# Moving the rope's rotation matmuls behind the score and transpose matmuls in a differential attention loop

### What does this kernel compute?

```python
q = apply_rope(q.reshape(B, L, N_ATTN_HEADS, 2, HEAD_DIM), cos, sin)   # t * c + rotate_half(t) * s
k = apply_rope(k.reshape(B, L, N_ATTN_HEADS, 2, HEAD_DIM), cos, sin)
...
s = jnp.einsum('bqhcd,bkhcd->bhcqk', q_blk, k).astype(jnp.float32) * scale
s = jnp.where(mask, s, -jnp.inf)
p = jax.nn.softmax(s, axis=-1)
a = p[:, :, 0] - lam * p[:, :, 1]
return jnp.einsum('bhqk,bkhe->bqhe', a.astype(v.dtype), v)
...
z = layer_norm(z, ln_g, ln_b)        # of the convolution's output, its sums are made in the same phase
```

### What was edited?

In TensorE's loop over units, the rotation of chunk u + 3 is issued behind the scores of unit u + 2 and behind the transposes of unit u, where it was issued ahead of both. The instructions, their operands and their waits stay the same, and so do the programs of the other engines.

```diff
                 conv_mean_rows()
                 f = 0
                 for u in range(UNITS1):
-                    if 1 <= u <= 4:
-                        rotated(u + 3)
                     if u + 2 < UNITS1:
                         scores(u + 2)
                     differences_turned(u)
-                    if u == 6:
+                    if 1 <= u <= 4:
+                        rotated(u + 3)
+                    elif u == 6:
                         conv_square_rows()
                     elif u >= 11:
                         out_fill(f)
```

### What does the profiler show before the change?

The page is one execution under the profiler, slowest core; times in us unless marked ns, Lnnn a source line. Parts: engine busy times, 40 slices in busy tenths (PEclk is TensorE's granted clock), DMA queues, the critical chain, the costliest instruction groups (busy, mean ns, idle before and its releaser), DMA issues.

```text
span 2769.7 us, 47625 instructions
## 1 busy us (share of the span) xinstructions
PE 2612.4 (94%) x18775; PEld 2332.7 (84%) x18775; DVE 1164.5 (42%) x2027; ACT 966.3 (35%) x1715; POOL 1325.2 (48%) x790
## 2 busy tenths in 40 slices
PE   8979999999997999999899799899999989999999
PEld 7957999999984999999778687688877767788887
DVE  6874421225677532022667553201566622230210
ACT  4344322224435332222456212232555552321221
POOL 4762765667574466566734310122211155564562
PEclk9998999999998999999999898899999999999999
DMA  5210222223220122222223000221111142223222
GB/s 157 77 46 16 92 87 80 92 80 102 79 77 16 46 92 80 96 90 70 89 67 117 2 2 2 91 76 60 55 47 47 47 144 92 76 91 106 92 91 76
DMA packets 175677, 203.93 MB, mean 74 GB/s; under 512 B 6435, under 2 KB 160646, under 8 KB 175254
## 3 DMA queue, kind: packets, MB, share of 16 engines
q1 hardware_dynamic: 172176, 199.57, 21.8%
q10 hardware_dynamic: 3334, 2.06, 0.3%
HBM read 193.23 MB, written 8.39 MB: 73 GB/s over the span
## 4 chain that ended last, share of the span: by engine, by line
PE 77%; POOL 6%; issue 5%; DVE 3%; ACT 3%; POOLq 2%; DVEq 1%; DMA 1%; SPq 0%; ACTq 0%
PE ps L729 17%; PE ps L730 17%; PE ps L731 16%; PE ps L1595 6%; POOL wlo L2885 4%; PE ps L980 4%; PE ps L1475 3%; POOLq L2930 2%; PE ps L1457 1%; POOL hn_lo L2892 1%; POOL conv L2928 1%; PE ps L1237 1%; PE ps L1203 1%; PE ps L1445 1%; PE ps L1233 1%
## 5 line engine op out<-in xcount | busy, mean ns | idle before, releaser
L2885 POOL TENSOR_TENSOR wlo<-wraw,whi 128x1024 fp32r<-128x1024 f32 x364 | 877.7, 2432 | 924.2 <-ACT whi L1679 923.9
L729 PE MATMUL ps<-hn_hi,whi 128*128 128x264 f32 (+1 forms) x2752 | 894.4, 325 | 22.5 <-POOL wlo L2885 10.3
L730 PE MATMUL ps<-hn_lo,whi 128*128 128x264 f32 (+1 forms) x2752 | 881.5, 320 | 0.0
L731 PE MATMUL ps<-hn_hi,wlo 128*128 128x264 f32 (+1 forms) x2752 | 880.0, 320 | 0.0
L729 PEld LDWEIGHTS ps<-hn_hi,whi 128*128 128x128 f32 x2752 | 525.1, 191 | 61.9 <-issue 16.8
L731 PEld LDWEIGHTS ps<-hn_hi,wlo 128*128 128x128 f32 x2752 | 524.1, 190 | 36.2
L730 PEld LDWEIGHTS ps<-hn_lo,whi 128*128 128x128 f32 x2752 | 525.3, 191 | 32.0
L1679 ACT CAST whi<-wraw 128x2048 fp32r<-128x2048 f32 x182 | 346.5, 1904 | 547.0 <-PE ps L731 371.0
L729 PE MATMUL ps<-ff_hi,whi 128*128 128x264 f32 x704 | 201.4, 286 | 4.1 <-POOL wlo L2885 4.1
L731 PE MATMUL ps<-ff_hi,wlo 128*128 128x264 f32 x704 | 200.7, 285 | 0.0
L730 PE MATMUL ps<-ff_lo,whi 128*128 128x264 f32 x704 | 200.3, 285 | 0.0
(11 more groups left out here) (479 smaller groups left out, 4326.9 us busy)
## 6 DMA issues: line engine op xcount, KB each, us to landing
wraw<-in_w_in SPq DMA_DIRECT2D x54, 1024.0 KB, 5.1
wraw<-in_w_gate_up SPq DMA_DIRECT2D x44, 1024.0 KB, 5.0
wraw<-in_w_up SPq DMA_DIRECT2D x16, 1024.0 KB, 5.4
wraw<-in_w_down SPq DMA_DIRECT2D x16, 1024.0 KB, 4.8
wraw<-in_w_out SPq DMA_DIRECT2D x12, 1024.0 KB, 5.1
wraw<-in_w_down SPq DMA_DIRECT2D x16, 768.0 KB, 4.4
wraw<-in_w_down SPq DMA_DIRECT2D x16, 640.0 KB, 4.0
gate_dram<-gate_out SPq DMA_DIRECT2D x16, 256.0 KB, 2.0
```

The source lines that it names most:

```text
L729: nc.tensor.matmul(dst, whi[:, slot, c:c + P], rhs_hi, start=start, stop=False)
L730: nc.tensor.matmul(dst, whi[:, slot, c:c + P], rhs_lo, start=False, stop=False)
L731: return nc.tensor.matmul(dst, wlo[:, slot, c:c + P], rhs_hi, start=False, stop=stop)
L2885: last = nc.gpsimd.tensor_tensor(wlo[:, slot, part], wraw[:, slot, part], whi[:, slot, part].bitcast(F32), ALU.subtract)
```

### How long did it take before?

| | before |
| --- | --- |
| median of 3 runs | 2771.47 us (2759.09 to 2771.99) |
| profiled execution | 2771.47 us, span 2769.7 us |
| TensorE matmuls (PE) busy | 2612.4 us, 94% |
| VectorE (DVE) busy | 1164.5 us, 42% |
| ScalarE (ACT) busy | 966.3 us, 35% |
| GpSimd (POOL) busy | 1325.2 us, 48% |
| mean granted TensorE clock | 0.964 of full |

### What did the forecast say?

VectorE was taken to bound the attention phase. Rope waits of 14 us over two layers, less 1 us already waited in layer 1, less 2 us contention, plus 1 us TensorE clock gave +12 us: 2783 us, range 2771 to 2792 us.

### Did it help?

The edit cost 0.7% of the run time.

| | before | after |
| --- | --- | --- |
| median | 2767.31 us (5 runs, 2759.09 to 2771.99) | 2784.81 us (5 runs, 2783.25 to 2788.31) |
| profiled execution | 2771.47 us, span 2769.7 us | 2782.94 us, span 2781.1 us |
| mean granted TensorE clock | 0.964 | 0.959 |

The ratio is 1.007, 95% interval 1.0053 to 1.0088: 17.5 us slower. Every engine has the same instructions as before and only TensorE's order differs.

A forecast was written before the change was run, and what follows sets the result against it.

The forecast's parts named there:

- the phase is bound by VectorE: Attention phase, units 1 to 4 of layer 2: waits run from one VectorE instruction to the next, VectorE busy 16.76 of 18 us.
- scores issued earlier gain nothing: Score matmuls that now start earlier on TensorE bring no gain, since their maxima stand behind the rope on VectorE.
- each rope waits for the transposes and the rotation: Four ropes a layer wait after the difference for transposes (0.55 us) and rotation (1.06 us): 1.5 to 2.1 us each.
- TensorE's clock is worth 1 us over both layers: Granted TensorE clock, 0.81 in this stretch, won't rise with longer waits; the forecast added 1 us for it.
- less contention with GpSimd gives back 2 us: One-column ratio (line 2410), 14.3% of the chain, slowed while GpSimd works; more idle VectorE takes off 2 us over both layers.
- The way said to be the strongest to no loss: Contention relief and earlier scores pay for most of the ropes' waits in the attention phase; time stays near 2772 us.

### Why was the prediction right in its mechanism and short in one term?

The cause of the 17.5 us is that in units 1 to 4 VectorE computes the difference and then wants the rotation, and the change made TensorE turn that very difference before it makes the rotation. VectorE, which the phase runs on, stood idle for it 9.6 and 9.7 us in the two layers, where it had stood idle 1.0 us and not at all: 18.3 us more. The stretch of each layer from the transposes of unit 0 to VectorE's reciprocal in unit 7, which holds all the moved rotations, grew by 18.0 us over both layers, and the median by 17.5 us. With the rotation put back ahead of the transposes and left behind the scores, the kernel took 2770.71 us, 1.0009 of the time before (0.9988 to 1.0031).

- **That the phase is bound by VectorE** was right. With TensorE's changed order kept, and VectorE given its mask and maximum to do before the rope, the waits went down to 3.7 and 3.6 us a layer and the time to 2779.01 us. The waits fell by 12.0 us over both layers, the one-column ratio took 4.7 us more because it now ran beside GpSimd's product, and the stretches got shorter by 7.2 us, close to the difference.
- **That scores issued earlier gain nothing** was right, and they cost a little: with the rotation only behind the scores the stretches were 2.0 us longer than before.
- **That each rope waits for the transposes and the rotation, 1.5 to 2.1 us, 7 us a layer,** was right in what is waited for and too small in size: the four waits were 2.54, 2.76, 2.58 and 1.80 us in layer 2. The sum used 0.55 us for three transposes and 1.06 us for the rotation. The row with 1.06 us is the rotation of unit 3; unit 2's own took 1.97 us in the same trace, and the eight rotations of both layers lay between 1.05 and 2.13 us. So long ones were there to be seen, but with the rotation ahead of the difference they cost only the one wait of 1.0 us, for a rotation of 1.97 us in unit 4 of layer 1.
- **That TensorE's clock is worth 1 us over both layers** is the step that failed: the term was too small. The forecast was that the granted clock, 0.81 in this stretch, would not rise. It fell to 0.65, with TensorE idle for 1.6 to 3.1 us ahead of each unit's transposes, and of the eight rotations behind them six took 1.96 or 1.97 us and two 1.51 and 1.54 us, where the sum had 1.06. With spare matmuls in that idle time the clock was 0.85 (from 844 to 867 us), the rotations of units 2 to 4 took 1.06 or 1.07 us, the waits were 7.1 us a layer, the stretches 5.9 us shorter and the median 5.1 us lower. So the part of the lower clock that this run took away made 2.5 us a layer, 5 us in all. What is left of it is not measured: unit 1's rotation still took 1.97 us there and its rope waited 2.54 us; the other three waited 1.3 to 1.6 us. That these waits come to the forecast 7 us a layer is therefore partly chance. The Trainium skill says in "TensorE: Matmul & The Clock Gate", Part 1, that TensorE's clock is throttled unless activity releases it, between 1.2 and 2.4 GHz. The trace agrees: the same rotation of unit 2 took 1.97 us without the spare matmuls and 1.06 us with them, 1.9 to 1.
- **That less contention with GpSimd gives back 2 us** was right in kind and too large. The one-column ratio of units 2 to 5 took 0.46, 0.41, 0.57 and 0.90 us before, 2.34 us, and 1.38 us after in layer 2; in layer 1 it took 1.67 us before and 1.42 us after. That is 1.2 us over both layers.

In sum: 18.3 us of waits, less 1.2 us of contention, and 0.5 us more that the reciprocal at the end waited for ScalarE, make 17.6 us of the 18.0 us by which the stretches grew. The predicted 2783 us is close to the measured 2784.81 us, and part of that is luck: the median of before was 2771.47 us when the forecast was made and 2767.31 us in the runs that it was compared in, so the change cost 17.5 us where 12 were forecast. More of the chance, 0.52, had been put on a change within 0.5% than on the slower outcome that came, 0.44. The way said to be the strongest to no loss, contention relief and earlier scores paying for the waits, is ruled out: the one gave 1.2 us, the other nothing.

What stays open: the stretches between these parts were 2.5 us (from layer 1 to layer 2) and 3.4 us (from layer 2 to the second block) longer in the trace after, with the same instructions. In the run with spare matmuls the first was 2.3 us longer than before too, 2.5 us in the one with the rotation ahead of the transposes, whose time was not higher beyond its interval, and 6.0 us in the one with the rope behind the maxima. Inside the second block the trace after was 10.6 us shorter than the trace before. No run here says what sets them, so the close match of 18.0 and 17.5 us is no proof to the microsecond; over all recorded runs the medians lie 19.9 us apart.

### What carries over to other kernels?

When a matmul is moved behind another in program order, ask what the other one waits for: here a matmul that needed nothing new was put behind one that needs the instruction just before its reader, and so ran into a round trip between two engines once per unit. Cost such a round trip with the durations that the engine will have after the wait, and look at all instances of an instruction, not at one: here the rotation stood in the trace before with 1.05 to 2.13 us, and after the change six of eight took 1.96 or 1.97 us. If the order can't be undone, give the waiting engine its next independent work first (2779.01 us here, against 2784.81 us), and look at what that then collides with.

### What did the runs show of the hardware?

- With idle time of 1.6 to 3.1 us once per unit, TensorE's granted clock was 0.65 in the mean, and rotations took 1.97 us, against 0.85 and 1.06 us where spare matmuls filled part of the gap. More matmuls made the kernel faster: the two touched stretches took 67.9 us in place of 73.8, and the median was 2779.67 against 2784.81 us.
- The clock was not low in all of that time. In unit 3 of layer 2 the four transposes behind 2.46 us of idle time took 0.72 us, close to the 0.66 us of the kernel before, and the rotation right behind them took 1.97 us; the granted clock was 0.98 from 863 to 865 us, 0.88 from 865 to 867 and 0.50 from 867 to 869. So the first instruction after a wait does not tell what the next one costs.
- A VectorE instruction on one column, 0.22 us alone, took 1.25 us when it started 0.07 us behind a GpSimd tensor_tensor of 1.30 us, and ended with it. The Trainium skill says in "SBUF — State Buffer", section "SBUF: two separate sides", that VectorE and GpSimd share a port pair as an exclusive lock: a GpSimd operation that starts first has it for its whole instruction, and a VectorE operation with two inputs in SBUF is blocked until then. The trace agrees: in the kernel after, the ratio starting at 864.02 took 0.40 us, up to 864.42, and GpSimd's product ran from 863.12 to 864.41. So in these rows the price of the small instruction is set by when it starts, not by its size.
